# A small projection in three fp32r passes behind the fourth query chunk, in place of plain fp32 behind the second

**Trace summary.** One profiled execution on the slowest core, in us unless ns is written; L12 is line 12 of the kernel. 1 busy time (PEld: TensorE's weight loads), 2 busy tenths in 40 slices (PEclk: granted clock), 3 DMA queues, 4 the chain that ended last, 5 costly groups with the idle time before them and its releaser, 6 DMA issues.

```text
span 815.3 us, 15727 instructions
## 1 busy us (share of the span) xinstructions
PE 798.6 (98%) x6359; PEld 768.2 (94%) x6359; DVE 591.5 (73%) x980; ACT 478.7 (59%) x839; POOL 84.0 (10%) x174
## 2 busy tenths in 40 slices
PE   9999999999999999999999999999999999999994
PEld 7998999999899898999999999999999999999993
DVE  5996946845745758888898898776688887655554
ACT  5883845745656568565556665433548887633432
POOL 0223112112112002000000000000000000001212
PEclk9999999999999999999999999999999999999997
DMA  8557445345335224354454444655555555555531
GB/s 305 168 175 271 130 130 156 104 130 158 116 108 174 77 91 156 119 150 132 134 152 134 150 134 126 222 172 162 163 161 163 157 166 169 158 162 173 161 125 59
DMA packets 34809, 123.33 MB, mean 151 GB/s; under 512 B 4272, under 2 KB 4928, under 8 KB 34480
## 3 DMA queue, kind: packets, MB, share of 16 engines
q1 hardware_dynamic: 30960, 109.49, 43.1%
q0 software_dynamic: 3008, 10.98, 3.8%
q10 hardware_dynamic: 768, 1.84, 0.6%
HBM read 118.26 MB, written 4.04 MB: 150 GB/s over the span
## 4 chain that ended last, share of the span: by engine, by line
PE 90%; DVE 5%; ACT 3%; DMA 1%; issue 1%; ACTq 0%; DVEq 0%
PE ps_acc L437 16%; PE ps_acc L438 16%; PE ps_acc L439 16%; PE ps_row L438 3%; PE ps_row L439 3%; PE ps_row L437 3%; PE ps_cb L438 2%; PE ps_tr L438 2%; PE ps_tr L439 2%; PE ps_cb L439 2%; PE ps_tr L437 2%; PE ps_cb L437 2%; DMA wraw<-in_wst 1%; PE ps_row L778 1%; PE ps_acc L561 1%
## 5 line engine op out<-in xcount | busy, mean ns | idle before, releaser
L1335 DVE TENSOR_TENSOR wlo<-wraw,whi 128x1024 fp32r<-128x1024 f32 x203 | 246.8, 1222 | 147.0 <-ACT whi L938 146.2
L938 ACT CAST whi<-wraw 128x1024 fp32r<-128x1024 f32 x203 | 212.2, 1047 | 129.9 <-DMA wraw<-in_wst 129.4
L437 PE MATMUL ps_acc<-xh,whi 128*128 128x288 f32 x560 | 171.0, 305 | 0.0
L438 PE MATMUL ps_acc<-xl,whi 128*128 128x288 f32 x560 | 165.2, 295 | 0.0
L439 PE MATMUL ps_acc<-xh,wlo 128*128 128x288 f32 x560 | 165.1, 295 | 0.0
L437 PEld LDWEIGHTS ps_acc<-xh,whi 128*128 128x128 f32 x560 | 105.3, 188 | 7.8 <-issue 7.2
L438 PEld LDWEIGHTS ps_acc<-xl,whi 128*128 128x128 f32 x560 | 105.4, 188 | 0.5
L439 PEld LDWEIGHTS ps_acc<-xh,wlo 128*128 128x128 f32 x560 | 105.3, 188 | 0.0
L1392 DVE SCALAR_TENSOR_TENSOR cv<-xp,vec,cv 128x292 f32<-128x292 f32 x96 | 50.2, 523 | 7.9 <-ACT cv L1000 5.5
L437 PE MATMUL ps_acc<-o_h,whi 128*128 128x288 f32 x128 | 39.5, 308 | 0.0
L438 PE MATMUL ps_acc<-o_l,whi 128*128 128x288 f32 x128 | 37.7, 295 | 0.0
(11 more groups left out here) (463 smaller groups left out, 2280.8 us busy)
## 6 DMA issues: line engine op xcount, KB each, us to landing
wraw<-in_wst SPq DMA_DIRECT2D x203, 512.0 KB, 3.5
side<-in_ukT POOLq DMA_DIRECT2D x8, 256.0 KB, 3.8
side_v<-in_ukT POOLq DMA_DIRECT2D x8, 256.0 KB, 3.4
out_ssm<-s_out POOLq DMA_DIRECT2D x8, 256.0 KB, 2.5
x<-in_xT ACTq DMA_DIRECT2D x4, 288.0 KB, 4.7
ax<-in_xT POOLq DMA_DIRECT2D x1, 1152.0 KB, 6.1
out_y<-d SPq DMA_DIRECT2D x4, 288.0 KB, 2.1
ckvT<-in_cacheT POOLq DMA_DIRECT2D x1, 1024.0 KB, 6.5
```

What stands on the lines that cost most here:

```text
L437: pe.matmul(out, w, mh, start=first, stop=False)
L438: pe.matmul(out, w, ml, start=False, stop=False)
L938: act.copy(whi[:, s % RING, :], wraw[:, s % RING, :]).then_inc(split_hi, 1)
L1335: tt(wlo[:, s % RING, :], wraw[:, s % RING, :], whi[:, s % RING, :].bitcast(F32), ALU.subtract).then_inc(split_lo, 1)
```

**Timings so far.**

| | before |
|---|---|
| time, median of 3 runs | 817.0 us |
| profiled execution: time, span | 817.15 us, 815.3 us |
| granted TensorE clock (mean) | 0.995 of 2.4 GHz |
| TensorE (PE) busy | 798.6 us, 98% of the span |
| VectorE (DVE) busy | 591.5 us, 73% |
| ScalarE (ACT) busy | 478.7 us, 59% |
| DMA, mean | 151 GB/s |
| chain of work that ended last | PE 90%, DVE 5%, ACT 3%, DMA 1% |
| PE waits of 0.2 us or more from 12 to 110 us | 0.4 us for the squares of the latent sum (L500), 0.3 us for `ckv_l`, 0.2 us for `qab` |

**Computes.**

```python
proj = x @ lp['w_in']                     # x: 288 frames x 1024
gate_pre, z, xbc, dt_raw, q_a, kv_a = jnp.split(proj, IN_SPLITS, axis=-1)
dt = jax.nn.softplus(dt_raw + lp['dt_bias'])          # 32 step sizes per frame, for the SSD scan
q = (_rmsnorm(q_a) * lp['q_norm_g']) @ lp['w_q_b']    # q_a: 512 columns
ckv, kpe = jnp.split(kv_a, [KV_RANK], axis=-1)        # 512 latent columns and 64 rotary key columns
ckv = _rmsnorm(ckv) * lp['kv_norm_g']
kpe = _rope(kpe, pos)
```

**Patch.** The weights `wmisc` are split into two new fp32r tiles, `wm_h` (by ScalarE, ahead of emptying the bank of q0) and `wm_l` (by VectorE, behind the split of the fourth chunk). The projection becomes 24 fp32r matmuls on `xh` and `xl` and moves from behind q1 to behind q3. On VectorE the work on its result moves behind the split of the seventh chunk. The counts of two semaphores follow.

```diff
         x0 = at("x0", [P, KB, T], Z_O)
         wmisc = after("wmisc", [P, KB, 96])
+        wm_l = at("wm_l", [P, KB, 96], end[0] - KB * 96 * 4, F32R)
+        wm_h = after("wm_h", [P, KB, 96], F32R)
...
             first_chunk()
             by_part(("q", 1))
-            pe.wait_ge(misc_in, 16)
-            for k in range(KB):
-                mm = pe.matmul(ps_ss[0:96, 0:T], wmisc[:, k, :], x0[:, k, :], start=k == 0, stop=k == KB - 1)
-            mm.then_inc(misc_done, 1)
             for j in range(2, RB):
                 dense(("q", j), open_turn(("q", j)))
+            pe.wait_ge(xl_done, 2 * PIECES + 1)
+            for k in range(KB):
+                mm = passes(ps_ss[0:96, 0:T], wm_h[:, k, :], wm_l[:, k, :], *x_rows(k), k == 0, k == KB - 1)
+            mm.then_inc(misc_done, 1)
             dense(("c", 0), open_turn(("c", 0)))
             pe.wait_ge(const_in, 48)
             lat_sums(0)
...
             for j in range(RB):
                 ahead(("q", j))
+                if j == 0:
+                    act.wait_ge(misc_in, 16)
+                    act.copy(wm_h[:], wmisc[:]).then_inc(m_act, 1)
                 latent(("q", j), j)
...
             for j in range(3):
                 ahead(("q", j))
+                if j == 0:
+                    dve.wait_ge(m_act, 1)
+                    tt(wm_l[:], wmisc[:], wm_h[:].bitcast(F32), ALU.subtract).then_inc(xl_done, 1)
+            ahead(("q", 3))
             dve.wait_ge(misc_done, 1)
             dve.wait_ge(const_in, 48)
             dve.tensor_copy(kt[:, 0, :], ps_ss[0:32, 0:T])
...
             stt(dt_a[:], dt_r[:], -1.0, dt_r[:], ALU.mult, ALU.min).then_inc(dt_pre, 1)
-            ahead(("q", 3))
             dve.wait_ge(const_in, 48)
```

More of the change, by code:

```diff
@@ L519, in _ @@
             dense(("x", 3), open_turn(("x", 3)))
-            pe.wait_ge(m_act, 6)
+            pe.wait_ge(m_act, 7)
             pe.wait_ge(dend_ready, 1)
@@ L980, in _ @@
             latent(("c", 2), RB + 2)
-            act.wait_ge(m_act, 1)
+            act.wait_ge(m_act, 2)
             act.activation(dt_a[:], dt_a[:], ACT.Ln, bias=1.0).then_inc(m_act, 1)
@@ L1422, in _ @@
             ahead(("c", 2))
-            dve.wait_ge(m_act, 3)
+            dve.wait_ge(m_act, 4)
             link(stt(dt_v[:], dt_r[:], 0.0, dt_a[:], ALU.max, ALU.add))
@@ L1441, in _ @@
             conv(1)
-            dve.wait_ge(m_act, 6)
+            dve.wait_ge(m_act, 7)
             dve.tensor_scalar(dend[:], ident[0:32, 0:32], small[:, 1:2], None, ALU.mult).then_inc(dend_ready, 1)
```

**Outcome.** The edit hardly moved the run time (+0.37%).

Over six runs on each side, taken in turn, the changed kernel takes 819.84 us (819.47 to 821.21) and the kernel before 817.11 us (816.76 to 817.48): a ratio of 1.0037, 95% interval 1.0028 to 1.0047. It is slower, by 2.7 us. The profiled execution's span is 818.2 us, where it was 815.3.

What follows compares the result with a forecast made beforehand. The prediction took TensorE, busy for 98% of the span, to bound the kernel. Two waits less the shorter projection, 1.65 + 1.88 - 0.58 = 2.95 us slower, gave 820.0 us, range 818.3 to 822.0.

Steps and rivals of the forecast that it cites:

- TensorE bounds the kernel, and a delay early on is not won back: Whole kernel: TensorE is busy 98% of the span; ScalarE and VectorE work costs time only where TensorE must wait.
- Three passes are shorter than plain fp32 by 0.58 us: Small projection on TensorE: 24 fp32r passes take 3.18 us where plain fp32 held it 3.76, 0.58 us less.
- The third query chunk (q2) waits about 1.65 us for its bank: Accumulator 0, emptied behind ScalarE's new 768-column copy: third query chunk can start at 15.08 instead of 13.43, 1.65 us idle.
- TensorE waits 1.88 us more for the squares behind the projection's result: First latent sum: VectorE has the sums ready near 29.68, TensorE wants them at 27.80, 1.88 us more waiting.
- The sum of 2.95 us: Total loss, 1.65 + 1.88 - 0.58 = 2.95 us, with no further growth expected after the opening stretch.
- The other side, both waits hidden, 816.4 us: Rival: earlier bank and squares not holding TensorE leave only the 0.58 us gain, 816.4 us; faster by over 0.2%: 0.05.

**Why the prediction was right.**

The kernel became 2.7 us slower (819.84 against 817.11 us) because the projection no longer stands where it covered two things that TensorE then had to wait for: 1.61 us for a PSUM bank that ScalarE had not emptied yet, and 1.90 us for the squares of the query latent, which VectorE adds up. With the place alone changed, in plain fp32, the kernel took 820.57 us, 3.4 us more than before; with the form alone changed, at the old place, 816.33 us, 0.8 us less. The two effects add up to 2.6 us, close to the 2.7 of the whole change.

*TensorE bounds the kernel, and a delay early on is not won back.* Right: its busy time was 798.6 us before and 798.5 after, and the kernel after was 2.87 us behind at the first latent sum (29.69 against 26.82), 2.83 at the second, 2.9 at the end. It need not be so for every delay: in the run in which ScalarE emptied the banks of the first two chunks ahead of its new copy and VectorE took the squares ahead of the projection's result, the kernel was 0.73 us behind at the second sum and 0.33 at the first use of `ckv_h`, 22 us later.

*Three passes are shorter than plain fp32 by 0.58 us.* Right in kind, too small. With the form alone changed the second latent sum came 0.64 us earlier, after a start 0.09 us later (13.52 against 13.43): 0.73 us. The projection itself fell from 3.76 to 3.15. The other 0.12 is the switch back: behind the fp32 matmuls the next chunk's second weight load came 0.24 us after its first, behind fp32r 0.12. Per block of 128 rows, fp32 took 0.47 us and the three fp32r matmuls 0.40, so 16% was saved. The Trainium skill, "FP8 and Floating Point Precision", section "TensorE Precision Notes", says that true fp32 takes four passes through the array; as an estimate from that, three passes would save a quarter. The trace agrees only in part.

*The third query chunk (q2) waits about 1.65 us for its bank.* Right: 1.61 us. ScalarE's copy of 768 columns took 0.83 us (0.79 was reckoned), and emptying the bank began only at 14.39, where it had begun at 13.60. The squares were held in the same way: their last input was written by 22.19, and VectorE added them up from 28.34, behind its wait for the projection. The Trainium skill, "TensorE: Matmul & The Clock Gate", section "Architectural detail: the array is 16× 32×32, not 1× 128×128", says that ScalarE and VectorE take their instructions strictly in order. The trace agrees; both waits here are of that kind, an instruction that was ready standing behind one that was not needed yet. About half of the wait for the bank is the copy and half the place: with the place alone changed, and no copy, q2 started 0.82 us late. But taking the copy out of the way does not give its half back: when the bank was emptied ahead of the copy, q2 started 0.82 us earlier, the fourth chunk (q3) then waited 0.52 us for the bank of q1, and the kernel took 819.51 us. With both banks emptied first it took 819.07. The prediction let q3 follow q2 at once without looking at that other bank; that came true by a margin of 0.2 us (emptied at 18.08, wanted at 18.28), which is luck.

*TensorE waits 1.88 us more for the squares behind the projection's result.* Right: 1.90 us, from the end of the latent chunk c0 at 27.79 to 29.69, though two small errors cancel in it. VectorE's work from its first copy to the last sum took 4.62 us (24.95 to 29.57), where 4.71 was reckoned, and TensorE started 0.12 us behind the last sum, which the prediction left out. The 0.35 us from the end of the projection to VectorE's first copy, for which the prediction showed no row, measured 0.33. With the squares taken first this wait was gone and the wait at the second latent sum grew by 0.41 us, so that the second sum came 1.59 us earlier than in the change; the kernel took 817.92 us.

*The sum of 2.95 us.* The parts measured, 1.61 + 1.90 - 0.73, give 2.78; the times moved by 2.73. The forecast was 0.2 us too high, mostly by the gain that was taken too small.

*The other side, both waits hidden, 816.4 us.* That is what the form alone at the old place measured, 816.33. With both banks emptied ahead of the copy and the squares taken first, at the new place, the kernel took 817.14 us, ratio 1.0003 (0.9993 to 1.0013) to the kernel before. Not all waiting was gone in it (about 0.8 us for the bank of q0, and 0.41 us more at the second sum), but the shorter projection made up for most of that, and the time cannot be told from that of the kernel before.

**What to carry to other kernels.**

Before moving a piece of work out of a busy engine's stream, ask what it covered there: between the second and the third query chunk it hid the emptying of a bank, and ahead of the first latent chunk its late place held up an in-order engine that had something more urgent behind it. Read both from the timeline: the time at which each buffer comes free against the time at which it would then be wanted, and for every in-order engine what stands behind the new wait. When one wait is taken away, look for the next one close behind (here the other bank, and the second meeting of the two engines), since savings of single waits do not add.

Ask also why a buffer comes free as late as it does. TensorE had gone on from q0 to q1 at 10.34 us, so ScalarE could have emptied the bank of q0 long before: it stood idle for 1.19 us until 12.70, waiting for a weight chunk from DMA, with the emptying behind that chunk's rounding. Putting the emptying ahead of the rounding was not tried.

**What the runs showed of the hardware.**

Idle stretches of 1.5 and 1.8 us between weight loads did not lower TensorE's clock: from 12 to 30 us, and from 30 to 60, the granted clock stayed at 1.00 of 2.4 GHz, and the passes behind each of them went on at 0.13 us. Going from fp32 matmuls to fp32r costs about 0.12 us once, at the second weight load (17.19 and 17.43 in the kernel before, where 0.12 to 0.13 us is usual). Going the other way cost nothing of the kind: the first fp32 weight load of the projection there came 1.06 us after the first of eight fp32r passes (12.37 to 13.43), 0.13 us a pass.
